# Up projection with 128 moving columns per float32 weight block in place of 66

### What is the reference?

```python
D_MODEL, SEQ, D_FF, FFN_CONV = 1024, 512, 2816, 3

def conv_glu_ffn(xn, w_up, conv_ffn, w_down):
    h = causal_dwconv(xn @ w_up, conv_ffn)       # w_up: 1024 x 5632
    gate, up = jnp.split(h, 2, axis=-1)
    return (jax.nn.silu(gate) * up) @ w_down     # w_down: 2816 x 1024

# in reference():
h = h + hybrid_mixer(rmsnorm(h, norm1_g[l]), ...)
h = h + conv_glu_ffn(rmsnorm(h, norm2_g[l]), w_up[l], conv_ffn[l], w_down[l])
```

### Which lines change?

Each of the 352 matmuls of the up stage passes 128 columns of `r32`, beginning at its own tile: the 66 of the tile, and 62 more that belong to the next tile, or, behind the eighth tile, 62 zeros. The outputs of a bank stand 128 columns apart in place of 66, so four fill its 512 columns; VectorE reads the first 66 of each. `r32` becomes flat and 62 columns longer (PAD), and `w_h4` and `w_l4`, behind it in the overlay, move by as much. VectorE clears the added columns by one instruction ahead of the residual's additions. Since tile 3's added columns lie in tile 4, the wait for the second half of `r32` stands ahead of k = 3 in place of k = 4. The loaded weights, their stream, the useful outputs and all that follows are the same.

```diff
+PAD = P - ROWS
...
-            [("r32", [P, KT, ROWS]), ("w_h4", [P, KT * P], F32R), ("w_l4", [P, KT * P], F32R)])
+            [("r32", [P, KT * ROWS + PAD]), ("w_h4", [P, KT * P], F32R), ("w_l4", [P, KT * P], F32R)])
...
-                    c = (2 * (kf % 2) + j) * ROWS
+                    c = (2 * (kf % 2) + j) * P
                     for k in range(KT):
-                        if kf == 0 and j == 0 and k % 4 == 0:
-                            pe.wait_ge(sig["r32_ok"], k // 4 + 1)
+                        if kf == 0 and j == 0 and k in (0, 3):
+                            pe.wait_ge(sig["r32_ok"], k // 3 + 1)
                         at_w = (j * KT + k) * P
-                        mm = pe.matmul(acc[a % 2][:, c:c + ROWS], w[:, at_w:at_w + P], r32[:, k, :], start=k == 0, stop=k == KT - 1)
+                        mm = pe.matmul(acc[a % 2][:, c:c + P], w[:, at_w:at_w + P], r32[:, k * ROWS:k * ROWS + P], start=k == 0, stop=k == KT - 1)
...
+            dve.tensor_scalar(r32[:, KT * ROWS:], ident[:, 0:PAD], 0.0, None, ALU.mult)
             dve.wait_ge(sig["xres_in"], 16)
...
-                dve.tensor_tensor(r32[:, b, :], gb[n][:, 0:4 * ROWS].rearrange("p (j t) -> p j t", j=4),
+                dve.tensor_tensor(r32[:, 4 * n * ROWS:4 * (n + 1) * ROWS].rearrange("p (j t) -> p j t", j=4), gb[n][:, 0:4 * ROWS].rearrange("p (j t) -> p j t", j=4),
...
-                dve.tensor_tensor(u, acc[(A_UP + g) % 2][:, 0:4 * ROWS].rearrange("p (j t) -> p j t", j=4),
+                dve.tensor_tensor(u, four(acc[(A_UP + g) % 2])[:, :, 0:ROWS],
```

### Where does the old version spend its time?

One profiled execution on the slowest core, in us unless ns is written; L12 is line 12 of the kernel. 1 busy time (PEld: TensorE's weight loads), 2 busy tenths in 40 slices (PEclk: granted clock), 3 DMA queues, 4 the chain that ended last, 5 costly groups with the idle time before them and its releaser, 6 DMA issues.

```text
span 500.0 us, 6224 instructions; the slowest of 8 cores (427.7 to 500.0 us)
## 1 busy us (share of the span) xinstructions
PE 467.4 (93%) x2254; PEld 389.7 (78%) x2254; DVE 289.0 (58%) x619; ACT 179.7 (36%) x368; POOL 136.6 (27%) x122
## 2 busy tenths in 40 slices
PE   6889997899999989988799999999999999999993
PEld 2657885788888867866688545899999999999851
DVE  3876999745665677769665557313222212343795
ACT  4515443226253655756467225100000000111671
POOL 3500121575335657985576000000000000000000
PEclk9799999999999989999899999755555555555798
DMA  7974220125221654568457599943455444455630
GB/s 226 302 278 153 86 84 14 71 84 173 82 85 41 222 180 149 193 212 271 168 165 227 172 296 360 320 149 131 159 168 169 155 129 147 159 169 168 197 140 21
DMA packets 13095, 83.41 MB, mean 167 GB/s; under 512 B 1542, under 2 KB 1798, under 8 KB 3594
## 3 DMA queue, kind: packets, MB, share of 16 engines
q1 hardware_dynamic: 13066, 83.02, 50.6%
HBM read 82.76 MB, written 0.26 MB: 166 GB/s over the span
## 4 chain that ended last, share of the span: by engine, by line
PE 72%; DVE 17%; POOL 5%; issue 2%; ACT 2%; DMA 2%; SPq 0%; DVEq 0%; ACTq 0%; POOLq 0%
PE acc L884 30%; PE acc L512 4%; PE acc L488 3%; DVE w_l L1292 3%; PE acc L458 3%; PE acc L490 3%; PE acc L489 3%; PE acc L460 3%; PE acc L459 3%; PE gb L904 3%; POOL w_l L1174 2%; PE gb L905 2%; DVE cy L1343 2%; PE gb L658 2%; DMA x_in<-xT_in 2%
## 5 line engine op out<-in xcount | busy, mean ns | idle before, releaser
L884 PE MATMUL acc<-r,ring 128*128 128x66 f32 x704 | 148.5, 417 | 0.0
L884 PEld LDWEIGHTS acc<-r,ring 128*128 128x128 f32 x704 | 148.3, 329 | 0.0
L920 ACT CAST w_h<-ring 128x512 fp32r<-128x512 f32 x188 | 110.0, 619 | 88.1 <-PE acc L490 42.0
L1292 DVE TENSOR_TENSOR w_l<-ring,w_h 128x512 fp32r<-128x512 f32 x94 | 80.5, 860 | 36.1 <-ACT w_h L920 35.8
L1174 POOL TENSOR_TENSOR w_l<-ring,w_h 128x512 fp32r<-128x512 f32 x54 | 76.2, 1415 | 53.2 <-ACT w_h L920 52.9
L1707 DVE TENSOR_TENSOR u_sb<-acc,rf_row 128x264 f32<-128x264 f32 x11 | 4.8, 433 | 100.1 <-PE acc L884 84.0
L488 PE MATMUL acc<-w_h,xw_h 128*128 128x512 f32 x96 | 44.4, 463 | 8.1 <-DVE w_l L1292 6.2
L458 PE MATMUL acc<-xg_h,w_h 128*128 128x512 f32 x112 | 46.7, 417 | 2.1 <-DVE w_l L1292 2.1
L1154 ACT ACTIVATE yth<-yc 128x128 f32<-128x128 f32 x11 | 3.4, 309 | 123.6 <-DVE yc L1716 123.6
L460 PE MATMUL acc<-xg_h,w_l 128*128 128x512 f32 x112 | 43.8, 391 | 0.0
L459 PE MATMUL acc<-xg_l,w_h 128*128 128x512 f32 x112 | 43.7, 390 | 0.0
(11 more groups left out here) (288 smaller groups left out, 662.7 us busy)
## 6 DMA issues: line engine op xcount, KB each, us to landing
ring<-wstream_in SPq DMA_DIRECT2D x74, 1024.0 KB, 5.4
x_in<-xT_in SPq DMA_DIRECT2D x4, 512.0 KB, 9.0
ring<-wstream_in SPq DMA_DIRECT2D x2, 512.0 KB, 9.9
msk<-masks_in SPq DMA_DIRECT2D x1, 832.0 KB, 7.7
xres<-xres_in SPq DMA_DIRECT2D x1, 264.0 KB
gf<-gf_in SPq DMA_DIRECT2D x1, 264.0 KB
amask<-amask_in SPq DMA_DIRECT2D x1, 256.0 KB, 21.6
out<-res SPq DMA_DIRECT2D x2, 128.0 KB, 2.5
```

What stands on the lines that cost most here:

```text
L884: mm = pe.matmul(acc[a % 2][:, c:c + ROWS], w[:, at_w:at_w + P], r32[:, k, :], start=k == 0, stop=k == KT - 1)
L920: act.copy(w_h[place(p)][:, piece_half(hf)], piece_raw(p, hf)).then_inc(sig["hi_ok"], 1)
L1292: dve.tensor_tensor(w_l[place(p)][:, c], piece_raw(p, 0), w_h[place(p)][:, c].bitcast(F32), ALU.subtract)\
```

### What were the times without the change?

| what | us |
|---|---|
| median of 3 runs | 502.45 |
| lowest and highest of them | 501.64, 532.04 |
| the profiled execution's own time | 501.92 |
| its span: the slowest core's first to last instruction (core 4) | 500.0 |
| the shortest span of a core in it (core 2) | 427.7 |

### What did the forecast say?

Taken to bound the kernel: three cores whose up stage ran at half clock. At full clock core 0 is slowest: 430.9 + 0.1 + 0.1 = 431.1 us, plus 1.9 around the span and 0.5 to the median, 433.5 us; range 430 to 446.

### Did it help?

Run time went down by 13.7%.

The changed kernel takes 433.13 us (median of 4 runs, 432.84 to 433.81), against 502.07 us before (median of 4, 501.64 to 532.04): a ratio of 0.863, 95% interval 0.861 to 0.865. The prediction was 433.5 us.

What follows compares the result with a forecast made beforehand.

Steps and rivals of the forecast that it cites:

- The pace of the wide passes: Up stage: 128-column passes start as far apart as 66-column ones, about 0.112 us; the added columns cost 0.
- The sum: Whole kernel: core 0's 430.9 us plus 0.1 and 0.1 gives a 431.1 us span, and 433.5 us in all.
- The clearing: VectorE's new 128x62 instruction ahead of the residual's addition: 0.1 us on the path, bounds 0 and 0.43.
- the earlier wait: Up stage's start, wait for r32's second half ahead of k = 3: 0 to 0.2 us, taken as 0.1.
- What lies around the span: Execution time outside the slowest core's span: 1.9 us, from 501.92 at a span of 500.0.
- All cores at the upper level: Up stage: clock 1.00 on every core, the stage falling from 148.5 to 78.8 us on cores 3 to 5.
- no core at 0.50 in the stage: Sign against the rival that the clock falls all the same on some core: 502.5 us, chance 0.08.
- none between: Sign against the rival of a level between, from too much current: 459 us, or 452 by the skill's limiter; chance 0.08.
- the stream at 293 to 299 GB/s: Sign against the rival that the weight stream becomes the bound: 443.5 us if supply fell to 260 GB/s; chance 0.04.
- The step: Up stage, clock step: 66 columns stand close to the edge, nearly twice the width holds the clock on all cores.
- a side remark worth 0 to 2 us: Stage's start, TensorE's pause for the residual: a core may drop and recover, losing some 1.5 us; taken as 0.
- The Trainium skill's rule: Idle gaps lose TensorE's clock, keeping busy restores it; by it padding is no use and time stays at 502.5 us.

Runs made afterwards that it cites:

- e7: Kernel before, with TensorE's pause ahead of the second residual turn filled by five unread float32 matmuls of 66 columns; 432.6 us, ratio 0.866.
- e1: Changed kernel with each up-stage pass 66 columns wide again, all other edits of the change kept; 502.6 us.
- e4: Kernel before, with TensorE's pause ahead of the second residual turn filled by five unread matmuls of 512 columns; 432.75 us, ratio 0.863.
- e11: Kernel before, with its first up matmul waiting for both halves of r32, which lengthens TensorE's pause by some 0.7 us; 503.5 us.
- e10: Changed kernel with 128-column passes in the first hidden tile only, 66 columns in the other 21; 433.6 us, ratio 0.865.
- e3: Changed kernel with 66-column passes in the first 4 hidden tiles, 128 columns after; 444.8 us.
- e6: Changed kernel with TensorE made to wait once ahead of hidden tile 8 for VectorE's hidden blocks of tiles 6 and 7; 439.4 us.
- e9: Changed kernel with 128-column passes in hidden tiles 4 and 5 only, 66 columns in the other twenty; 445.2 us.
- e5: Kernel before, with TensorE made to wait once ahead of hidden tile 8 for VectorE's hidden blocks of tiles 6 and 7; 506.15 us, ratio 1.013.

### Why was the prediction right, and where a reason was not?

- **The pace of the wide passes: right.** Taken from the chunk work's short rows as the same 0.112 us; measured 0.1118 over 608 records. The cost of nearly doubling the columns is nil. That the next block's load sets the pace is the likely reason, as PEld is busy throughout, but no run changed the loads.
- **The sum: right to a few tenths.** The clearing cost 0.09 to 0.10 us on the path, expected 0.1; the earlier wait about 0.07 us, expected 0.1; the span is 431.1 us, as worked out. What lies around the span was 432.84 - 431.1 = 1.7 us for 1.9. The slowest core is again one that had held the clock before.
- **All cores at the upper level: right**, in all 4 runs by the spans and mean clocks. The rivals' marks are absent in the profiled one: no core at 0.50 in the stage, none between, and the stream at 293 to 299 GB/s on eight cores.
- **Why they are: half right.** The step said that the stage with 66 columns "stands close to the edge" by its width, and that wider passes move it away. The runs put two things in its place. Passes of 66 columns keep the upper level as well as the lower one for the whole stage (e7, and the fallen cores of the earlier trace rows and e1). What loses it is TensorE's pause for the residual with such passes behind it: filled, no core falls (e4, e7); lengthened, three times as many do (e11). And what the 128 columns do is forestall the fall when they stand right behind the pause (e10, and the change itself), or undo it later (e3, e6, e9). In the prediction the pause was a side remark worth 0 to 2 us; together with the narrow passes behind it, it makes the 70 us, and either without the other left no core fallen. That the forecast came true all the same was in part luck: it needed only that 128 columns hold the clock, for whatever reason.
- **The Trainium skill's rule was set aside too far.** The Trainium skill ("TensorE: Matmul & The Clock Gate", "Why this matters for your kernels") says that idle gaps between bursts cost the clock. For the fall the runs agree in kind (e5, e7, e11), but a gap of 0.78 us was enough here on 65 of 288 cores, much shorter than the gaps that its table warns of. For the way back, a busy engine wasn't enough: at 66 columns PE and PEld are counted as busy without a break for 60 us at 0.50 (e1), and 128 columns bring it back within 6 us of the pause's end (e6).

Left open: why the other edits by themselves raise the share of fallen cores from 65 of 288 to 46 of 80 (e1), and what decides which cores fall, since every core has the same pauses (0.78 us on core 0, which held the clock, and on core 4, which lost it).

### What carries over to other kernels?

Look at every core's granted clock before any other view: where one program on eight cores has two kinds of spans, compare their clocks in the stage in which they part; the better cores are a measurement of what a cure would give. Where wider passes cost no time, as 128 columns in place of 66 did here, widening them lets the stage get over a pause: of 4.1 us, at a price of 2 us (e6). Filling the one pause ahead of it with unread matmuls, of 512 or of 66 columns, gives the same time here in two lines, but protects against that pause alone (e5 shows what the next one would cost).

### What did the runs show of the hardware that was not expected?

- A stage that keeps either level of the clock: 66-column passes ran at 0.50 for up to 148 us and at 1.00 for 79 us, on the same cores in different runs, with PE and PEld counted as fully busy at both levels.
- An idle time of 0.78 us in TensorE, together with narrow passes behind it, decides over some 70 us: with the pause 65 of 288 cores fell, with it filled none of 64 (e4 and e7).
- In two runs two neighbouring cores (6 and 7 of the kernel before, 2 and 3 of e1) ended together at 442.5 and 442.9 us, and at 446.2 and 446.5 us, with mean clocks near 0.91 and 0.89, between the two kinds. They were not profiled, and their cause is open; if their up stages changed level on the way, 66-column passes don't keep it in every case.
